# Two searches alternated on VectorE, and two groups of a weighted sum placed elsewhere, in a two-layer mixer and expert trunk

## The chip, the cores and the metric

The kernel runs on one core of one Trainium2 chip. The metric is the device time of one execution in microseconds (us); lower is better. The time before is the median of three runs, 2620.67 us (2619.61 to 2624.93).

## The reference

Two layers of a trunk are applied to 128 context ("prompt") tokens and to 256 latent ("sample") tokens, all 1024 wide, in fp32. A layer normalises, projects to four mixers (a Mamba-2 scan, a gated delta rule, a Fourier mix, windowed attention), projects back, and then adds a product-key expert layer (PEER). This case is about that last part:

```python
q = (xt @ w_q).reshape(t, 8, 2, 128)
s = einsum('thpc,hpkc->thpk', q, sub_keys)          # 8 heads x 2 halves x 128 keys
s_top, i_top = lax.top_k(s, 16)                      # 16 best keys of each half
cand = s_top[:, :, 0, :, None] + s_top[:, :, 1, None, :]
best, pos = lax.top_k(cand, 16)                      # 16 best pairs of each head
idx = take_along_axis(i_top0 * 128 + i_top1, pos)    # 128 experts per token
act = gelu(einsum('ted,td->te', u_tab[idx], x))      # u rows
out = einsum('te,ted->td', softmax(best) * act, v_tab[idx])   # v rows
```

So each token draws 128 rows of 4 KB from the table u, and the same 128 from the table v.

## The kernel before

**Units.** A unit is one group of tokens in one layer, in this order: unit 0 prompt, layer 0 (one tile of 128 tokens); unit 1 sample, layer 0 (two tiles); unit 2 prompt, layer 1; unit 3 sample, layer 1. Each goes through the mixing stages norm, proj, intra, scan, fnet, att, out, query, topk, and then through its expert rows.

**Rows.** GpSimd gathers expert rows by indirect DMA (L561): one transfer brings one slot (one of 128 experts) of 128 tokens, 128 rows of 4 KB, into one of 12 buffers of `ring`. It goes in one fixed order through all 1536 transfers, waits for `idx_ready` ahead of a tile's u rows, for `idxT_copied` ahead of its v rows, and for the buffer to be used. A u row is multiplied and summed by a custom instruction of VectorE (L2001); a v row is weighted and summed by TensorE into `pv` (the matmuls `pv<-sb_ring,sb_wcol`, L584), four rows being one group.

**Order.** Each engine's instructions are written in one order. While unit u goes through its mixing stages, the rows of unit u − 1 are put in between as side items. `SAMPLE_WEAVE` (for units 1 and 3) and `PROMPT_WEAVE` say how many groups of four rows follow each point of a stage; `gap(u, stage, point)` writes them. What is left is written at the unit's end (drain).

**Query.** TensorE makes 16 column blocks of q, each with a point for side items behind it, and after blocks 4, 8, 12 and at the end the scores of one quarter (two heads). ScalarE copies them out of PSUM (`s_copied`, semaphore act_tail) into `dec` (first tile) and `cv` (second tile). VectorE takes quarter after quarter (`st_query`, L1890). It waits for the quarter's scores and finds the 16 best keys of each list (`top16`, L1874): MAX8, FIND_INDEX8, MATCH_REPLACE8, MAX8, FIND_INDEX8, over 4 lists (prompt) or 8 (sample), L1877 to L1886, and a cast (L1900). Then `quarter` (L1904) adds up the 72 candidate cells of each head (L1912 to L1916), searches them with the same `top16` over 2 or 4 heads, decodes the positions (L1922 to L1931), marks, multiplies and sums (L1941 to L1949) and writes expert numbers (L1953). Between dependent groups VectorE waits for its own semaphore dve_step, since its instructions overlap. `st_topk` copies the numbers (L1962, idx_ready), and a transpose on TensorE gives `idxT` (L1969).

**Weight blocks** of 1 MB come on SyncE's queue, each when the buffer's last use is over.

Of the kernel before, what the change touches and what calls it, by code (L numbers as in the profile page):

```python
# [79 lines left out]
def constants():  # L80
# [59 lines left out]
SAMPLE_WEAVE = {  # L140
    "norm1": ([1], 1), "proj": ([1, 1, 0, 1, 1, 0, 1, 0, 1, 0, 0, 1, 0, 1, 0, 1, 0, 1, 0], 1),
    "intra0": ([1, 1, 0, 1, 1, 1, 1, 1, 1, 0], 0), "intra1": ([1, 1, 0, 1, 1, 1, 0, 1, 1, 0], 0),
    "scan": ([1, 0, 0, 1, 0, 0, 1, 0], 0), "fnet": ([], 1), "attp": ([1, 1], 0), "att0": ([0, 2, 0], 0), "att1": ([0, 2, 0], 0), "out": ([0, 0, 0, 1, 0, 0, 1], 0),
    "query": ([3] + [0, 1, 1, 1] * 2 + [1, 1, 1, 1] * 2, 1), "topk0": ([5], 0), "topk1": ([1], 0)}
FIRST_WEAVE = {
    "intra0": ({k: 1 for k in range(10)}, 1), "scan": ({6: 1, 7: 2}, 2), "fnet": ({}, 1), "attp": ({0: 2}, 1),
    "att0": ({0: 1, 1: 1, 2: 1}, 1), "out": ({3: 4}, 0), "query": ({0: 4}, 8), "topk0": ({}, 0)}
# [121 lines left out]
def build(nc, a, outs, seen):  # L269
# [3 lines left out]
    _, CW, _ = constants()  # L273
# [7 lines left out]
    with ExitStack() as ctx:  # L281
# [1235 lines left out]
        def _(dve):  # L1517
            step, stepped = stepper("dve_step")
            tt, ts, stt = dve.tensor_tensor, dve.tensor_scalar, dve.scalar_tensor_tensor
# [352 lines left out]

            def top16(rows, n, vals, idx):

                for lo in (0, 8):
                    for r in range(n):
                        last = dve.max(vals(r)[:, lo:lo + 8], rows(r))  # L1877
                    last.then_inc(*step())
                    dve.wait_ge(*stepped())
                    for r in range(n):  # L1880
                        last = dve.max_index(idx(r)[:, lo:lo + 8], vals(r)[:, lo:lo + 8], rows(r))  # L1881
                    last.then_inc(*step())
                    dve.wait_ge(*stepped())
                    if lo == 0:
                        for r in range(n):
                            last = dve.match_replace(rows(r), vals(r)[:, 0:8], rows(r), -3.0e38)  # L1886
                        last.then_inc(*step())
                        dve.wait_ge(*stepped())

            def st_query(u):  # L1890
                g, l, nt, NC, c0 = dims(u)
                norm(u, 1)
                scr = [dec[:, :, :, :].rearrange("p a b c -> p (a b c)").rearrange("p (a b) -> p a b", b=P),
                       cv[:, 0:8, :].rearrange("p a b -> p (a b)").rearrange("p (a b) -> p a b", b=P)]
                for k in range(4):
                    gap(u, "query", 4 * k + 4)
                    for i in range(nt):
                        dve.wait_ge(*done("s_copied", (u, i, k)))
                    top16(lambda r: scr[r // 4][:, 4 * k + r % 4, :], 4 * nt, lambda r: v16[:, k, r, :], lambda r: i16u[:, r, :])
                    dve.tensor_copy(i16f[:, k, 0:4 * nt, :], i16u[:, 0:4 * nt, :]).then_inc(*step())  # L1900
                    dve.wait_ge(*stepped())
                    quarter(u, k)

            def quarter(u, k):  # L1904

                nt = dims(u)[2]
                nh = 2 * nt
                v = v16[:, k, 0:2 * nh, :].rearrange("p (h t) e -> p h t e", t=2)
                num = i16f[:, k, 0:2 * nh, :].rearrange("p (h t) e -> p h t e", t=2)
                for a0, a1, width, at in CELLS:  # L1910
                    rows = a1 - a0
                    last = tt(cand[:, 0:nh, at:at + rows * width].rearrange("p h (a b) -> p h a b", b=width),  # L1912
                              bc2(v[:, :, 0, a0:a1], width),
                              v[:, :, 1, 0:width].unsqueeze(2).to_broadcast((P, nh, rows, width)), ALU.add)
                dve.tensor_copy(rise[:, 0:nh, 0:1], num[:, :, 0, 0:1])
                last = tt(rise[:, 0:nh, 1:16], num[:, :, 0, 1:16], num[:, :, 0, 0:15], ALU.subtract)  # L1916
                last.then_inc(*step())
                dve.wait_ge(*stepped())
                top16(lambda r: cand[:, r, :], nh, lambda r: best[:, k, r, :], lambda r: pos[:, 1, 16 * r:16 * r + 16])

                n = 16 * nh
                ts(pos[:, 0, 0:n], pos[:, 1, 0:n], float(CELLS[1][3]), None, ALU.is_ge).then_inc(*step())  # L1922
                dve.wait_ge(*stepped())
                for _, _, _, at in CELLS[2:]:
                    stt(pos[:, 0, 0:n], pos[:, 1, 0:n], float(at), pos[:, 0, 0:n], ALU.is_ge, ALU.add).then_inc(*step())
                    dve.wait_ge(*stepped())
                tt(pos[:, 0, 0:n], c15[:, 0:1].to_broadcast((P, n)), pos[:, 0, 0:n], ALU.logical_shift_right).then_inc(*step())
                dve.wait_ge(*stepped())
                tt(pos[:, 2, 0:n], pos[:, 1, 0:n], pos[:, 0, 0:n], ALU.bitwise_and).then_inc(*step())
                dve.wait_ge(*stepped())  # L1930
                dve.tensor_copy(posf[:, :, 0:n], pos[:, 1:3, 0:n]).then_inc(*step())  # L1931
                dve.wait_ge(*stepped())

                for s in range(2):
                    eq = big_at(4096, 4, 16, 16)[:, 0:nh]
                    at = posf[:, s, 0:n].rearrange("p (h s) -> p h s", s=16)
                    out = hexp[:, s, 0:n].rearrange("p (h s) -> p h s", s=16)
                    mark, of, pick = ((con("cell_rows"), rise[:, 0:nh, :], ALU.is_ge), (con("iota16"), num[:, :, 1, :], ALU.is_equal))[s]
                    halves = ((slice(0, 8), 8), (slice(8, 16), 16))
                    for z, m in halves:  # L1940
                        last = tt(eq[:, :, z, 0:m], bc2(at[:, :, z], m), bc1(bc1(mark[:, 0:m], 8), nh), pick)  # L1941
                    last.then_inc(*step())
                    dve.wait_ge(*stepped())
                    for z, m in halves:
                        last = tt(eq[:, :, z, 0:m], eq[:, :, z, 0:m], of[:, :, 0:m].unsqueeze(2).to_broadcast((P, nh, 8, m)), ALU.mult)
                    last.then_inc(*step())
                    dve.wait_ge(*stepped())
                    for z, m in halves:
                        last = dve.tensor_reduce(out[:, :, z], eq[:, :, z, 0:m], AX_X, ALU.add)  # L1949
                    last.then_inc(*step())  # L1950
                    dve.wait_ge(*stepped())
# [160 lines left out]
```

## Time and profile before

| | |
|---|---|
| median of three runs | 2620.67 us |
| profiled execution: its time, its span | 2637.35 us, 2635.6 us |
| TensorE matmul busy | 1741.6 us (66%) |
| VectorE busy | 1563.3 us (59%) |
| GpSimd busy | 1452.5 us (55%) |
| DMA | 959.35 MB, mean 364 GB/s |
| of it GpSimd's gathers (q0) | 805.40 MB in 768 + 768 transfers, 77.1% of the engines' span |
| idx_ready of units 0, 1, 2, 3 (L1962) | 293.01, 772.08, 1448.09, 1978.12 us |

The page cuts the span in 40 slices of 66 us; a digit is the busy share in tenths:

```profile
DVE  2314899851689999931108279981499999900000
PEclk8989799878996555589999999978995555599999
DMA  9488599766999999999999989866999999999999
GB/s 395 160 326 319 219 421 345 259 227 235 405 410 420 420 420 420 420 361 412 403 415 420 388 330 375 286 226 231 376 411 381 420 420 420 420 420 419 412 420 371
```

Times in the trace are from the span's start. A row of a timeline has start, duration, engine, line, operation, output and input, count, and in brackets the idle time before it with what ended it. Where rows of one kind are merged the duration is that of all of them together; since instructions overlap, a row may start before the one ahead of it has ended. DVE is VectorE, PE TensorE, ACT ScalarE, POOL GpSimd.

### The profile page before, as it was taken

The page shows a single profiled execution, that of the slowest core. Times are in us where ns is not written, and L with a number is a line of the kernel's source. Part 1 is how long each engine was busy: PE and PEld are TensorE (multiplying, and loading weights), DVE is VectorE, ACT ScalarE, POOL GpSimd, SP SyncE. Part 2 cuts the span into 40 slices and gives each one's busy share as a digit, 9 for nine tenths or more (in the row PEclk, how much of TensorE's full clock was granted, in tenths as well). Part 3 has the DMA queues.
Part 4 walks back from the last instruction along what each step waited for, and adds up shares of the span by engine and source line. Part 5 has one row for each costly group of instructions (what it writes and reads, how often), then busy time and mean ns, then how long its engine had stood idle before and what let it go on. Part 6 is the DMA issues. An engine that isn't in the chain of part 4 may idle for free.

```text
span 2635.6 us, 27950 instructions
## 1 busy us (share of the span) xinstructions
PE 1741.6 (66%) x10250; PEld 1070.4 (41%) x10250; DVE 1563.3 (59%) x4010; ACT 372.9 (14%) x917; POOL 1452.5 (55%) x1540
## 2 busy tenths in 40 slices
PE   6979598778984011079888699868991000088888
PEld 5858477746634011044244188746641000011111
DVE  2314899851689999931108279981499999900000
ACT  3322132121111000010111132211110000000000
POOL 0000455443566676757765645443567777777775
PEclk8989799878996555589999999978995555599999
DMA  9488599766999999999999989866999999999999
GB/s 395 160 326 319 219 421 345 259 227 235 405 410 420 420 420 420 420 361 412 403 415 420 388 330 375 286 226 231 376 411 381 420 420 420 420 420 419 412 420 371
DMA packets 249495, 959.35 MB, mean 364 GB/s; under 512 B 32400, under 2 KB 33680, under 8 KB 231568
## 3 DMA queue, kind: packets, MB, share of 16 engines
q0 software_dynamic: 221184, 805.40, 77.1%
q1 hardware_dynamic: 19584, 142.62, 13.6%
q10 hardware_dynamic: 8592, 9.56, 1.0%
q8 instruction: 82, 1.34, 0.2%
q14 instruction: 53, 0.43, 0.0%
HBM read 955.11 MB, written 2.36 MB: 363 GB/s over the span
## 4 chain that ended last, share of the span: by engine, by line
POOL 26%; PE 24%; DVE 23%; DMA 13%; issue 10%; ACT 2%; ACTq 0%; SPq 0%; POOLq 0%; DVEq 0%
POOL sb_ring L561 26%; PE pb L584 18%; DVE sb_ring L2001 10%; DMA sb_ring<-in_peer_v,sb_idxT 6%; DMA sb_ring<-in_peer_u,sb_idxu 5%; PE pv L584 5%; DMA sb_wring<-in_w_in_blocks 1%; PE pb L587 1%; DVE sb_i16u L1881 1%; DVE sb_big L1572 1%; ACT sb_big L1127 1%; DMA sb_ring<-in_w_mod_blocks 1%; DVE sb_xe L1877 1%; ACT sb_hT L1127 1%; DVE sb_big L1694 1%
## 5 line engine op out<-in xcount | busy, mean ns | idle before, releaser
L561 POOL DMA_INDIRECT sb_ring<-in_peer_u,sb_idxu x768 | 724.7, 944 | 698.7 <-DVE sb_idxT L1969 293.7
L561 POOL DMA_INDIRECT sb_ring<-in_peer_v,sb_idxT x768 | 727.6, 947 | 469.8 <-issue 210.2
L2001 DVE CUSTOM_DVE_ANT_0 sb_ring<-sb_ring,pv 128x1024 f32<-128x1024 f32 x768 | 907.7, 1218 | 29.9 <-DMA sb_ring<-in_peer_u,sb_idxu 22.9
L584 PE MATMUL pv<-sb_ring,sb_wcol 128*32 128x512 f32 x3072 | 645.7, 616 | 75.5 <-DMA sb_ring<-in_peer_v,sb_idxT 67.3
L584 PE MATMUL pb<-sb_hT,sb_wring 128*128 128x256 f32 (+1 forms) x1920 | 372.3, 354 | 49.8 <-ACT sb_big L1127 26.4
L584 PEld LDWEIGHTS pb<-sb_hT,sb_wring 128*128 128x128 f32 x1920 | 319.5, 201 | 122.8 <-issue 73.5
L584 PEld LDWEIGHTS pv<-sb_ring,sb_wcol 128*32 128x32 f32 x3072 | 125.1, 110 | 542.4 <-DMA sb_ring<-in_peer_v,sb_idxT 367.5
L587 PE MATMUL pb<-sb_cst,sb_dots 128*128 128x128 f32 x6 | 2.4, 402 | 409.6 <-DVE sb_dots L2007 409.6
L584 PE MATMUL pb<-sb_big 128*128 128x128 f32 (+1 forms) x1696 | 202.7, 281 | 17.7 <-DVE sb_big L1690 14.2
L584 PEld LDWEIGHTS pb<-sb_big 128*128 128x128 f32 (+1 forms) x1696 | 192.4, 192 | 32.5 <-DVE sb_big L1690 18.0
L2038 DVE TENSOR_TENSOR sb_big<-pv,sb_big 128x512 f32<-128x512 f32 x4 | 2.7, 687 | 318.0 <-PE pv L584 318.0
L587 PEld LDWEIGHTS pb<-sb_cst,sb_dots 128*128 128x128 f32 x6 | 1.0, 160 | 412.2 <-DVE sb_dots L2007 412.2
L1127 ACT ACTIVATE sb_big<-pb 128x256 f32<-128x256 f32 (+3 forms) x192 | 72.9, 393 | 494.0 <-PE pb L584 473.0
L584 PE MATMUL pb<-sb_big,sb_cst 128*128 128x256 f32 (+5 forms) x232 | 49.4, 410 | 107.2 <-ACT sb_cinP L1127 44.1
L584 PE MATMUL pb<-sb_wring,sb_hT 128*128 128x256 f32 x352 | 82.9, 394 | 28.6 <-DVE sb_cv L1568 26.5
L1870 DVE SCALAR_TENSOR_TENSOR sb_xT<-pb,sb_modT,sb_xT 128x128 f32<-128x128 f32 (+1 forms) x32 | 13.3, 417 | 137.6 <-PE pb L584 137.6
L1877 DVE MAX8 sb_xe<-sb_dec 128x8 f32<-128x128 f32 x128 | 27.8, 279 | 106.7 <-ACT sb_cv L1127 65.3
L584 PEld LDWEIGHTS pb<-sb_big,sb_cst 128*128 128x128 f32 (+2 forms) x232 | 38.0, 224 | 117.3 <-ACT sb_big L1127 71.9
L584 PEld LDWEIGHTS pb<-sb_wring,sb_hT 128*128 128x128 f32 x352 | 69.0, 198 | 40.5 <-issue 27.5
L1690 DVE COPY_PREDICATED sb_big<-sb_lvl,pb 128x256 f32<-128x256 uint8 x60 | 29.5, 491 | 69.6 <-PE pb L584 69.6
L1127 ACT ACT_TABLE_LOAD x54 | 69.3, 1283 | 6.7 <-DVE sb_epsc L1527 4.1
L2001 DVE DVE_READ_ACCUMULATOR2_ANT sb_dots<- 128x1 f32 x768 | 63.1, 82 | 0.0
(240 smaller groups left out, 1690.0 us busy)
## 6 DMA issues: line engine op xcount, KB each, us to landing
sb_ring<-in_w_mod_blocks SPq DMA_DIRECT2D x38, 1024.0 KB, 7.0
sb_wring<-in_w_in_blocks SPq DMA_DIRECT2D x34, 1024.0 KB, 7.8
sb_wring<-in_w_q_blocks SPq DMA_DIRECT2D x26, 1024.0 KB, 8.0
sb_wring<-in_w_out_blocks SPq DMA_DIRECT2D x14, 1024.0 KB, 7.7
sb_ring<-in_peer_u,sb_idxu POOLq DMA_INDIRECT x768, 10.2
sb_ring<-in_peer_v,sb_idxT POOLq DMA_INDIRECT x768, 8.1
sb_wring<-in_w_mod_blocks SPq DMA_DIRECT2D x10, 1024.0 KB, 7.2
sb_ring<-in_w_in_blocks SPq DMA_DIRECT2D x6, 1024.0 KB, 14.3
```

The lines of the kernel that those rows point to most:

```text
L561: pool.indirect_dma_start(ring[:, j, :], None, a["tab_" + kind][l_of(q)], bass.IndirectOffsetOnAxis(ap=of, axis=0)).then_inc(rows_in[j], 16)
L584: return nc.tensor.matmul(out, lhsT, rhs, start=start, stop=stop)
L587: return nc.tensor.transpose(out, in_, ident[0:in_.shape[0], 0:in_.shape[0]])
L1127: return nc.scalar.activation(out, in_, f, **kw)
L1572: last = stt(y, cin[:, k % 2, n:n + NC], convT[:, k, n:n + 1], y, ALU.mult, ALU.add)
L1690: dve.copy_predicated(bit_columns(x, lv, d), bit_columns(bc1(lvl[:, 1 - d, lv, :], 4), lv, d), bit_columns(heads_of(pb[:, 2 + d, :]), lv, ...
L1694: dve.copy_predicated(bit_columns(xt, lv, 1 - d), bit_columns(bc1(lvl[:, d, lv, :], 4), lv, 1 - d), bit_columns(heads_of(pb[:, 4 + d, :]), ...
L1870: stt(x, pb[:, 4 + j % 2, 0:NC], modT[:, l, 16 + j, g:g + 1], x, ALU.mult, ALU.add) \
L1877: last = dve.max(vals(r)[:, lo:lo + 8], rows(r))
L1881: last = dve.max_index(idx(r)[:, lo:lo + 8], vals(r)[:, lo:lo + 8], rows(r))
L2001: dve.tensor_tensor_reduce(out=row, in0=row, in1=pv[:, :, :].rearrange("p a b -> p (a b)"), scale=1.0, scalar=0.0, op0=ALU.mult, op1=ALU.a ...
L2038: tt(scaled, pv[:, k, :], gaterow[:, o], ALU.mult).then_inc(*step())
```

## The change

`top16`, `lists` (the list search, a new function) and `quarter` become generators that yield after each instruction. `st_query` runs the list search of quarter 0 alone, and then writes an instruction of `quarter(k)` and one of `lists(k + 1)` in turn. Waits on dve_step stand ahead of the instruction that needs them, and the marks, products and sums of the two halves wait each for its own half. In `SAMPLE_WEAVE` two v groups leave the point in topk0 and stand at two points of out.

```diff
-    ... "out": ([0, 0, 0, 1, 0, 0, 1], 0),
-    ... "topk0": ([5], 0), "topk1": ([1], 0)}
+    ... "out": ([0, 1, 0, 1, 0, 1, 1], 0),
+    ... "topk0": ([3], 0), "topk1": ([1], 0)}
...
                 for lo in (0, 8):
                     for r in range(n):
-                        last = dve.max(vals(r)[:, lo:lo + 8], rows(r))
-                    last.then_inc(*step())
-                    dve.wait_ge(*stepped())
+                        counted(dve.max(vals(r)[:, lo:lo + 8], rows(r)), r)
+                        found = stepped()
+                        yield
+                    dve.wait_ge(*found)
...
             def st_query(u):
                 g, l, nt, NC, c0 = dims(u)
                 norm(u, 1)
+                for _ in lists(u, 0):
+                    pass
+                for k in range(4):
+                    ahead = lists(u, k + 1) if k < 3 else iter(())
+                    for _ in quarter(u, k):
+                        next(ahead, None)
+                    for _ in ahead:
+                        pass
+
+            def lists(u, k):
...
-                for k in range(4):
-                    gap(u, "query", 4 * k + 4)
-                    for i in range(nt):
-                        dve.wait_ge(*done("s_copied", (u, i, k)))
-                    top16(...)
-                    dve.tensor_copy(i16f[:, k, 0:4 * nt, :], i16u[:, 0:4 * nt, :]).then_inc(*step())
-                    dve.wait_ge(*stepped())
-                    quarter(u, k)
+                gap(u, "query", 4 * k + 4)
+                for i in range(nt):
+                    dve.wait_ge(*done("s_copied", (u, i, k)))
+                yield from top16(...)
+                dve.tensor_copy(i16f[:, k, 0:4 * nt, :], i16u[:, 0:4 * nt, :]).then_inc(*step())
+                dve.wait_ge(*stepped())
...
-                tt(pos[:, 2, 0:n], pos[:, 1, 0:n], pos[:, 0, 0:n], ALU.bitwise_and).then_inc(*step())
-                dve.wait_ge(*stepped())
+                made = stepped()
+                yield
+                dve.wait_ge(*made)
...
+                    marked = []
                     for z, m in halves:
-                        last = tt(eq[:, :, z, 0:m], bc2(at[:, :, z], m), bc1(bc1(mark[:, 0:m], 8), nh), pick)
-                    last.then_inc(*step())
-                    dve.wait_ge(*stepped())
+                        tt(eq[:, :, z, 0:m], bc2(at[:, :, z], m), bc1(bc1(mark[:, 0:m], 8), nh), pick).then_inc(*step())
+                        marked.append(stepped())
+                        yield
+                    times = []
+                    for (z, m), made in zip(halves, marked):
+                        dve.wait_ge(*made)
...
```

VectorE, the query of a sample unit, from the cast that ends the first list search (sb_xe holds the best scores of the lists, sb_tok the candidates), before:

```order
L1900 CAST sb_ke<-sb_i16u 128x128 [waits dve_step]
L1912 TENSOR_TENSOR sb_tok<-sb_xe 128x4x16 [waits dve_step]
L1912 TENSOR_TENSOR sb_tok<-sb_xe 128x4x24
L1912 TENSOR_TENSOR sb_tok<-sb_xe 128x4x16 x2
L1915 COPY sb_tok<-sb_ke 128x4
L1916 TENSOR_TENSOR sb_tok<-sb_ke 128x4x15
L1877 MAX sb_tok<-sb_tok 128x8 [waits dve_step]
```

The second list search there begins behind the whole quarter:

```order
L1949 TENSOR_REDUCE sb_tok<-sb_big 128x4x8 [waits dve_step]
L1949 TENSOR_REDUCE sb_tok<-sb_big 128x4x8
L1953 SCALAR_TENSOR_TENSOR sb_tok<-sb_tok 128x2x32 [waits dve_step]
L1877 MAX sb_xe<-sb_dec 128x8 [waits act_tail]
L1877 MAX sb_xe<-sb_dec 128x8 x3
```

The same place of VectorE in the changed kernel, from the same cast:

```order
L1917 CAST sb_ke<-sb_i16u 128x128 [waits dve_step]
L1928 TENSOR_TENSOR sb_tok<-sb_xe 128x4x16 [waits dve_step]
L1928 TENSOR_TENSOR sb_tok<-sb_xe 128x4x24
L1928 TENSOR_TENSOR sb_tok<-sb_xe 128x4x16 x2
L1931 COPY sb_tok<-sb_ke 128x4
L1932 TENSOR_TENSOR sb_tok<-sb_ke 128x4x15
L1880 MAX sb_xe<-sb_dec 128x8 [waits act_tail]
L1880 MAX sb_tok<-sb_tok 128x8 [waits dve_step]
L1880 MAX sb_xe<-sb_dec 128x8
L1880 MAX sb_tok<-sb_tok 128x8
L1880 MAX sb_xe<-sb_dec 128x8
L1880 MAX sb_tok<-sb_tok 128x8
```

The wait for ScalarE's copy of the second quarter's scores (act_tail) now stands behind the six cell instructions, ahead of the candidate search of the first quarter.

TensorE, the output projection of a sample unit (`pb<-sb_hT,sb_wring` is the projection, `pv<-sb_ring,sb_wcol` x8 one v group):

```order
-L584 MATMUL pb<-sb_hT,sb_wring 128x256 x32
-L584 MATMUL pv<-sb_ring,sb_wcol 32x512 x8
-L584 MATMUL pb<-sb_hT,sb_wring 128x256 x24
+L584 MATMUL pb<-sb_hT,sb_wring 128x256 x16
+L584 MATMUL pv<-sb_ring,sb_wcol 32x512 x8
+L584 MATMUL pb<-sb_hT,sb_wring 128x256 x16
+L584 MATMUL pv<-sb_ring,sb_wcol 32x512 x8
+L584 MATMUL pb<-sb_hT,sb_wring 128x256 x16
+L584 MATMUL pv<-sb_ring,sb_wcol 32x512 x8
+L584 MATMUL pb<-sb_hT,sb_wring 128x256 x8
```

Four groups stand in the projection in place of two (the fourth is behind these rows in both). TensorE, the end of the same unit's query, ahead of the transpose of the expert numbers (`sb_cst,sb_tok`):

```order
 L587 MATMUL pb<-sb_cst,sb_hT 128x128 x16
-L584 MATMUL pv<-sb_ring,sb_wcol 32x512 x48
+L584 MATMUL pv<-sb_ring,sb_wcol 32x512 x32
 L587 MATMUL pb<-sb_cst,sb_tok 128x128
 L584 MATMUL pv<-sb_ring,sb_wcol 32x512 x8
```

Four groups instead of six stand there. Within the query nothing moves on TensorE or ScalarE.

## Rows read from the trace of the kernel before

**Rows 1.** Busy time by stretch: length, engines' busy time, PEclk, DMA share, GB/s.

```profile
594.00:660.00 66.00, 58.61 (x291) 43.30 (x294) 8.33 (x11) 11.17 (x20) 20.13 (x21) 0.88 0.66 236
660.00:726.00 66.00, 66.00 (x399) 43.76 (x392) 46.40 (x251) 8.33 (x22) 39.45 (x41) 1.00 1.01 405
792.00:1122.00 330.00, 57.49 (x301) 51.92 (x301) 309.34 (x557) 25.56 (x63) 229.98 (x246) 0.58 1.03 420
1986.00:2310.00 324.00, 7.40 (x46) 6.50 (x46) 315.98 (x529) 6.64 (x15) 244.55 (x261) 0.51 1.03 419
```

**Rows 2.** First new transfers and last old rows of units 1 and 3.

```profile
776.97 1.90 PE L584 MATMUL pv<-sb_ring,sb_wcol 128*32 128x512 f32 x10 [0.18 <-DMA sb_ring<-in_peer_v,sb_idxT]
...
772.57 0.93 POOL L561 DMA_INDIRECT sb_ring<-in_peer_u,sb_idxu  x1 [4.80 <-DVE sb_gatew L1965]
...
1978.62 0.93 POOL L561 DMA_INDIRECT sb_ring<-in_peer_u,sb_idxu  x1 [5.86 <-DVE sb_gatew L1965]
...
1978.00:1980.00 2.00, 1.86 (x13) 0.64 (x17) 1.74 (x9) 0.31 (x1) 1.08 (x2) 0.80 0.00 0
1980.00:1982.00 2.00, 1.70 (x9) 0.18 (x1) 0.49 (x4) 0.31 (x1) 1.70 (x2) 0.50 0.84 238
```

**Rows 3.** Timeline of VectorE in the query of unit 1.

```profile
677.95 0.87 DVE L1877 MAX8 sb_xe<-sb_dec 128x8 f32<-128x128 f32 x4 [33.33 <-ACT sb_cv L1127]
...
688.22 0.66 DVE L1912 TENSOR_TENSOR sb_tok<-sb_xe 128x64 f32<-128x64 f32 x4
...
689.12 0.64 DVE L1877 MAX8 sb_tok<-sb_tok 128x8 f32<-128x72 f32 x4
...
771.82 0.22 DVE L1953 SCALAR_TENSOR_TENSOR sb_tok<-sb_tok 128x64 f32<-128x64 f32 x1
```

**Rows 4.** ScalarE's score copies, units 1 and 3, and the end of unit 3's query.

```profile
699.00 0.60 ACT L1127 ACTIVATE sb_cv<-pb 128x512 f32<-128x512 f32 x1 [0.30 <-PE pb L584]
...
722.81 0.60 ACT L1127 ACTIVATE sb_cv<-pb 128x512 f32<-128x512 f32 x1 [0.30 <-PE pb L584]
...
1928.79 0.60 ACT L1127 ACTIVATE sb_cv<-pb 128x512 f32<-128x512 f32 x1 [0.30 <-PE pb L584]
...
1977.86 0.23 DVE L1953 SCALAR_TENSOR_TENSOR sb_tok<-sb_tok 128x64 f32<-128x64 f32 x1
```

**Rows 5.** VectorE, timeline: dependent and independent neighbours, and two u rows.

```profile
235.80 0.87 DVE L1877 MAX8 sb_xe<-sb_dec 128x8 f32<-128x128 f32 x4 [18.78 <-ACT sb_dec L1127]
236.70 0.09 DVE L1881 MATCH_VALUE_LOAD sb_i16u<-sb_xe,sb_dec 128x8 f32 x1
236.78 0.28 DVE L1881 FIND_INDEX8 sb_i16u<-sb_xe,sb_dec 128x8 uint32<-128x128 f32 x1
236.98 0.07 DVE L1881 MATCH_VALUE_LOAD sb_i16u<-sb_xe,sb_dec 128x8 f32 x1
...
1990.36 1.22 DVE L2001 CUSTOM_DVE_ANT_0 sb_ring<-sb_ring,pv 128x1024 f32<-128x1024 f32 x1
...
1991.50 1.22 DVE L2001 CUSTOM_DVE_ANT_0 sb_ring<-sb_ring,pv 128x1024 f32<-128x1024 f32 x1
```

**Rows 6.** Unit 0's query: VectorE's cells and end, ScalarE's second copy.

```profile
241.37 0.51 DVE L1912 TENSOR_TENSOR sb_tok<-sb_xe 128x32 f32<-128x32 f32 x4
...
242.09 0.37 DVE L1877 MAX8 sb_tok<-sb_tok 128x8 f32<-128x72 f32 x2
...
243.21 0.60 ACT L1127 ACTIVATE sb_dec<-pb 128x512 f32<-128x512 f32 x1 [0.62 <-PE pb L584]
...
292.12 0.19 DVE L1953 SCALAR_TENSOR_TENSOR sb_tok<-sb_tok 128x32 f32<-128x32 f32 x1
```

**Rows 7.** TensorE in the output projection of unit 1.

```profile
600.38 14.05 PE L584 MATMUL pb<-sb_hT,sb_wring 128*128 128x256 f32 x64 [0.73 <-ACT sb_hT L1127]
614.36 1.92 PE L584 MATMUL pv<-sb_ring,sb_wcol 128*32 128x512 f32 x16
616.21 10.63 PE L584 MATMUL pb<-sb_hT,sb_wring 128*128 128x256 f32 x48
```

More of the change, by code:

```diff
@@ L142 @@
     "intra0": ([1, 1, 0, 1, 1, 1, 1, 1, 1, 0], 0), "intra1": ([1, 1, 0, 1, 1, 1, 0, 1, 1, 0], 0),
-    "scan": ([1, 0, 0, 1, 0, 0, 1, 0], 0), "fnet": ([], 1), "attp": ([1, 1], 0), "att0": ([0, 2, 0], 0), "att1": ([0, 2, 0], 0), "out": ([0, 0, 0, 1, 0, 0, 1], 0),
-    "query": ([3] + [0, 1, 1, 1] * 2 + [1, 1, 1, 1] * 2, 1), "topk0": ([5], 0), "topk1": ([1], 0)}
+    "scan": ([1, 0, 0, 1, 0, 0, 1, 0], 0), "fnet": ([], 1), "attp": ([1, 1], 0), "att0": ([0, 2, 0], 0), "att1": ([0, 2, 0], 0), "out": ([0, 1, 0, 1, 0, 1, 1], 0),
+    "query": ([3] + [0, 1, 1, 1] * 2 + [1, 1, 1, 1] * 2, 1), "topk0": ([3], 0), "topk1": ([1], 0)}
 FIRST_WEAVE = {
@@ L1873, in top16, with counted @@
             def top16(rows, n, vals, idx):
+                def counted(op, r):
+                    return op.then_inc(*step()) if r == n - 1 else op
                 for lo in (0, 8):
                     for r in range(n):
-                        last = dve.max(vals(r)[:, lo:lo + 8], rows(r))
-                    last.then_inc(*step())
-                    dve.wait_ge(*stepped())
+                        counted(dve.max(vals(r)[:, lo:lo + 8], rows(r)), r)
+                        found = stepped()
+                        yield
+                    dve.wait_ge(*found)
                     for r in range(n):
-                        last = dve.max_index(idx(r)[:, lo:lo + 8], vals(r)[:, lo:lo + 8], rows(r))
-                    last.then_inc(*step())
-                    dve.wait_ge(*stepped())
+                        counted(dve.max_index(idx(r)[:, lo:lo + 8], vals(r)[:, lo:lo + 8], rows(r)), r)
+                        found = stepped()
+                        yield
+                    dve.wait_ge(*found)
                     if lo == 0:
                         for r in range(n):
-                            last = dve.match_replace(rows(r), vals(r)[:, 0:8], rows(r), -3.0e38)
-                        last.then_inc(*step())
-                        dve.wait_ge(*stepped())
+                            counted(dve.match_replace(rows(r), vals(r)[:, 0:8], rows(r), -3.0e38), r)
+                            found = stepped()
+                            yield
+                        dve.wait_ge(*found)
             def st_query(u):
@@ L1892, in st_query @@
                 norm(u, 1)
+                for _ in lists(u, 0):
[7 more added lines that the diff above has]
+            def lists(u, k):
+                nt = dims(u)[2]
                 scr = [dec[:, :, :, :].rearrange("p a b c -> p (a b c)").rearrange("p (a b) -> p a b", b=P),
                        cv[:, 0:8, :].rearrange("p a b -> p (a b)").rearrange("p (a b) -> p a b", b=P)]
-                for k in range(4):
-                    gap(u, "query", 4 * k + 4)
-                    for i in range(nt):
-                        dve.wait_ge(*done("s_copied", (u, i, k)))
-                    top16(lambda r: scr[r // 4][:, 4 * k + r % 4, :], 4 * nt, lambda r: v16[:, k, r, :], lambda r: i16u[:, r, :])
-                    dve.tensor_copy(i16f[:, k, 0:4 * nt, :], i16u[:, 0:4 * nt, :]).then_inc(*step())
-                    dve.wait_ge(*stepped())
-                    quarter(u, k)
+                gap(u, "query", 4 * k + 4)
+                for i in range(nt):
+                    dve.wait_ge(*done("s_copied", (u, i, k)))
+                yield from top16(lambda r: scr[r // 4][:, 4 * k + r % 4, :], 4 * nt, lambda r: v16[:, k, r, :], lambda r: i16u[:, r, :])
+                dve.tensor_copy(i16f[:, k, 0:4 * nt, :], i16u[:, 0:4 * nt, :]).then_inc(*step())
+                dve.wait_ge(*stepped())
             def quarter(u, k):
@@ L1911, in quarter @@
                     rows = a1 - a0
-                    last = tt(cand[:, 0:nh, at:at + rows * width].rearrange("p h (a b) -> p h a b", b=width),
-                              bc2(v[:, :, 0, a0:a1], width),
-                              v[:, :, 1, 0:width].unsqueeze(2).to_broadcast((P, nh, rows, width)), ALU.add)
+                    tt(cand[:, 0:nh, at:at + rows * width].rearrange("p h (a b) -> p h a b", b=width),
+                       bc2(v[:, :, 0, a0:a1], width),
+                       v[:, :, 1, 0:width].unsqueeze(2).to_broadcast((P, nh, rows, width)), ALU.add)
@@ L1915, in quarter @@
                 dve.tensor_copy(rise[:, 0:nh, 0:1], num[:, :, 0, 0:1])
[L1916 to L1919, printed above, removed]
+                tt(rise[:, 0:nh, 1:16], num[:, :, 0, 1:16], num[:, :, 0, 0:15], ALU.subtract).then_inc(*step())
+                made = stepped()
@@ L1921, in quarter @@
+                yield
+                dve.wait_ge(*made)
+                yield from top16(lambda r: cand[:, r, :], nh, lambda r: best[:, k, r, :], lambda r: pos[:, 1, 16 * r:16 * r + 16])
                 n = 16 * nh
                 ts(pos[:, 0, 0:n], pos[:, 1, 0:n], float(CELLS[1][3]), None, ALU.is_ge).then_inc(*step())
-                dve.wait_ge(*stepped())
+                made = stepped()
+                yield
                 for _, _, _, at in CELLS[2:]:
+                    dve.wait_ge(*made)
@@ L1925, in quarter @@
                     stt(pos[:, 0, 0:n], pos[:, 1, 0:n], float(at), pos[:, 0, 0:n], ALU.is_ge, ALU.add).then_inc(*step())
-                    dve.wait_ge(*stepped())
+                    made = stepped()
+                    yield
+                dve.wait_ge(*made)
                 tt(pos[:, 0, 0:n], c15[:, 0:1].to_broadcast((P, n)), pos[:, 0, 0:n], ALU.logical_shift_right).then_inc(*step())
-                dve.wait_ge(*stepped())
+                made = stepped()
+                yield
+                dve.wait_ge(*made)
@@ L1929, in quarter @@
                 tt(pos[:, 2, 0:n], pos[:, 1, 0:n], pos[:, 0, 0:n], ALU.bitwise_and).then_inc(*step())
-                dve.wait_ge(*stepped())
+                made = stepped()
+                yield
+                dve.wait_ge(*made)
                 dve.tensor_copy(posf[:, :, 0:n], pos[:, 1:3, 0:n]).then_inc(*step())
-                dve.wait_ge(*stepped())
+                made = stepped()
+                yield
+                dve.wait_ge(*made)
                 for s in range(2):
@@ L1939, in quarter @@
                     halves = ((slice(0, 8), 8), (slice(8, 16), 16))
+                    marked = []
                     for z, m in halves:
-                        last = tt(eq[:, :, z, 0:m], bc2(at[:, :, z], m), bc1(bc1(mark[:, 0:m], 8), nh), pick)
[L1942 to L1951, printed above, removed]
+                        tt(eq[:, :, z, 0:m], bc2(at[:, :, z], m), bc1(bc1(mark[:, 0:m], 8), nh), pick).then_inc(*step())
+                        marked.append(stepped())
+                        yield
+                    times = []
+                    for (z, m), made in zip(halves, marked):
+                        dve.wait_ge(*made)
+                        tt(eq[:, :, z, 0:m], eq[:, :, z, 0:m], of[:, :, 0:m].unsqueeze(2).to_broadcast((P, nh, 8, m)), ALU.mult) \
+                            .then_inc(*step())
+                        times.append(stepped())
+                        yield
+                    for (z, m), made in zip(halves, times):
+                        dve.wait_ge(*made)
+                        dve.tensor_reduce(out[:, :, z], eq[:, :, z, 0:m], AX_X, ALU.add).then_inc(*step())
+                        made = stepped()
+                        yield
+                    dve.wait_ge(*made)
                 two = hexp[:, :, 0:n].rearrange("p s (i h) -> p s i h", i=nt)
```

## The prediction

> **What bounds the kernel now.** I read the 40 slices of the page first. The DMA engines move 400 to 420 GB/s over long stretches and far less in four places: the start, and the mixing stages of unit 0 and of the two sample units (1 and 3). I then read busy time by stage, the timelines of the query stages, and the waits of GpSimd's queue.
>
> A transfer of gathered rows is 128 rows of 4 KB: the page's 805.40 MB over 768 + 768 gathers is 0.524 MB, at 420 GB/s 1.25 us. Where there are such transfers to make, DMA sets the pace: 420 GB/s from 792 to 1122 us, 419 from 1986 to 2310 [rows 1]. In the output projection of a sample unit it moves 236 GB/s, since the transfers wait for buffers; in its query stage TensorE is busy for 66.00 of 66 us [rows 1]. So the time is three query stages, each ended by the list of experts (idx_ready) on which new transfers wait, and DMA-bound stretches between them. GpSimd waited for it in every one: in unit 1 for 4.80 us, with transfers of the old rows still under way (the last waits of TensorE for them end at 776.97), and in unit 3 for 5.86 us, with DMA at 0 GB/s just before [rows 2].
>
> VectorE in a query stage of a sample unit: from the first MAX8 (677.95) to the end of L1953 in the fourth quarter (772.04) are 94.1 us, 23.5 per quarter, without an idle us. Of them the list search is 10.3 (677.95 to 688.22), the candidate cells 0.9 (to 689.12), the rest of the quarter 12.3 [rows 3]. Unit 0 needs (292.31 − 235.80) / 4 = 14.1 per quarter: list 5.6, cells 0.7, rest 7.8 [rows 5, 6].
>
> **What the change removes.** After each group of like instructions VectorE waits for its own semaphore. In such a place the next instruction starts 0.03 us after the end (MAX8 ends at 236.67, the load starts at 236.70); without a dependence it starts 0.08 before the end (FIND_INDEX8 ends at 237.06, next load at 236.98). So one dependence costs 0.11 us [rows 5]. A semaphore signal and a satisfied wait on every instruction don't undo the overlap: the custom instructions of L2001 carry both, and the one at 1991.50 starts 0.08 before the end of that of 1990.36 [rows 5]. A quarter with its list has 24 such places (5 + 1 in the list, 1 + 5 + 6 before the marks, 6 in them). Interleaved, 22 go in a sample unit, 21 in a prompt unit, whose list runs out early; the last quarter has no list beside it and loses 4, by its finer waits. A sample unit's interleaved part is thus 23.5 − 0.9 − 22 × 0.11 = 20.2 instead of 22.6, unit 0's 14.1 − 0.7 − 21 × 0.11 = 11.1 instead of 13.4. Were nothing to wait, a query would gain about 70 × 0.11 = 7.7 us.
>
> The Trainium skill (VectorE: DVE Perf Modes, The DRAIN you can't avoid) speaks against this: it holds that the pipeline empties after every operation and that a semaphore after each costs nothing extra. By that rule the gain per dependence is 0, and the sum would be that of the second rival below. The trace shows 0.11 [rows 5], on small instructions, so I go by the row.
>
> **What it adds: a wait moved ahead.** The first MAX8 of list k+1 waits for the copies of its scores (ScalarE, act_tail). Before, it stands behind the whole of quarter k; now it stands behind the cells alone, with all the rest of quarter k behind it in VectorE's queue. Those copies come when TensorE has made them, and TensorE is full.
> - Unit 1: copies end at 699.60 and 723.41 [rows 4]. VectorE is through the cells of quarter 0 at 689.1 and stands until 699.7. Interleaved part to 719.9, cells to 720.8, again a wait until 723.5 (0.1 after the copy). From there 20.2 + 0.9 + 20.2 + 0.9 + 11.9 (the last quarter's 12.3 − 0.44) ends at 777.6, against 772.04: +5.6 us. The fourth list's scores are there in time, since before they didn't hold it either.
> - Unit 3: the third copy ends at 1929.39 [rows 4], so the end is 1929.5 + 54.1 = 1983.6, against 1978.09: +5.5 us.
> - Unit 0: the second copy ends at 243.81 [rows 6], the cells at 242.09. From 243.9: 3 × 11.1 + 3 × 0.7 + 7.4 (7.8 − 0.44) = 42.8, ends at 286.7, against 292.31: −5.6 us. Nothing but VectorE holds idx_ready there, and the mixing of unit 1 stands behind this query in VectorE's order, so all of it counts.
> - Unit 2: hidden. Its experts are wanted only when unit 1's rows are through; a few us cost nothing.
>
> **The two moved v groups.** Each is 4 rows: 1.9 us of TensorE and 5 us of DMA. In the output projection TensorE runs without a gap (600.38 + 14.05, then a group of 1.92, then the next block at 616.21 [rows 7]), so two more groups there push everything behind by 3.8 us in units 1 and 3. They let DMA run 8 rows = 10 us ahead, in a stretch where it has room (236 of 420 GB/s). But the gain is only real if idx_ready comes as early. It comes later: in unit 1 by 5.6 + 3.8 = 9.4 us, first new transfer issued at 772.57 + 9.4 = 782.0, flowing 1.7 later (in unit 3 it was issued at 1978.62 and DMA, at 0 until 1980, was busy for 0.84 of the next 2 us [rows 2]). Old rows are through at 777.0 − 10 + 3.8 = 770.8, so DMA idles 13 us and the stream is shifted by 783.7 − 777.0 = +6.7. In unit 3 DMA already stood still, so the shift is the whole 5.5 + 3.8 = +9.3.
>
> **Sum.** −5.6 + 6.7 + 9.3 = +10.4 us. What follows each query is DMA-bound or a chain that moves with it, so I take nothing back. The profiled execution took 2637.35 (span 2635.6), so 2647.8 by its own time; the median of the runs shown is 2620.67, 16.7 lower, and with the same shift I predict 2631.
>
> **Bounds.** Per dependence: 0.11 above (the whole difference of the rows), 0 below, and I take 0.11, since the L2001 rows carry both signal and wait. At 0: unit 0 ends at 243.9 + 3 × 13.4 + 3 × 0.7 + 7.8 = 294.0 (+1.7); unit 1 at 723.5 + 22.6 + 0.9 + 22.6 + 0.9 + 12.3 = 782.8 (+10.8, stream +11.9); unit 3 +10.7 + 3.8 = +14.5; in all +28.1. Interleaving could also lose something where unlike instructions follow one another; within a quarter such a pair is never independent but for L1912 to L1915, so a few us above that are open. Moved groups: 0 below, if the projection has slack that I don't see (7.6 less), 2.9 us each above, the length of such a group at half clock (about 4 more).
>
> **Rivals.**
> - Faster, as VectorE's time alone would have it: if scores came before the cells end, nothing waited, and each query gained its 7.7. Unit 0 then gives −7.4; idx_ready in units 1 and 3 comes 7.7 − 3.8 = 3.9 earlier, and as DMA has its old rows done by 770.8 it starts new ones at 772.57 − 3.9 + 1.7 = 770.4, a shift of −6.2; unit 3 −3.9. Sum −17.5: 2603. It decides from copies that come 10.5 us earlier than they do [rows 4] with TensorE full [rows 1]; against it. Chance 0.13.
> - No overlap gained by interleaving: +28.1, 2649. The rows on L2001 speak against it. Chance 0.1.
> - The projection takes the two groups for nothing: +10.4 − 7.6 = +2.8, 2623. TensorE's rows speak against it, but the gaps at its two ends could take some. Chance 0.13.
> - The change isn't what it says: the order shows that it is.
>
> **How the numbers follow.** My forecast, with +6 to +20 for gains between 0.11 and about 0.05, has 0.57; the rest, 0.07, is for DMA that catches up later in a gap behind unit 1 (1122 to 1188 us). Faster and slower are meant by over 0.2%, 5.2 us, about what a measurement can tell. Slower: 0.57 + 0.1 + part of the rest = 0.71; same: 0.13 and some of the rest, 0.16; faster 0.13. The range 2617 to 2645 takes in the third rival and gains down to 0.04 per dependence, and leaves out the first two, with some 0.2.
>
> **What would show it.** In the profile after: VectorE idle for about 10 us at the first MAX8 of the second list in units 1 and 3, ended by ScalarE's copy, 2 to 3 at the third list, and about 2 in unit 0; an interleaved part of 20.2 us; the first new u transfer later by some 4 us in unit 1 (9.4 less the 5.6 of unit 0), with GpSimd waiting about 20 us instead of 5; DMA at 0 for about 13 us in unit 1, and about 19 in unit 3 (4 before). I am wrong if score copies come earlier relative to the query's start, if parts of 22.6 stay 22.6, or if VectorE doesn't stand at the moved wait.

## The result and the profile after

The changed kernel takes 2632.8 us (median of 8 runs, 2629.13 to 2643.43) against 2621.68 (8 runs): the ratio is 1.0047, with a 95% interval of 1.003 to 1.0063. It is slower by 12 us (8 to 17); 10.4 was forecast. Its profiled execution took 2643.43 us, span 2641.6.

Single executions differ by some us in stages that the change doesn't touch: the query of unit 0 began at 228.62 us after and at 235.80 before. So I compare stages by their own length, and sums by the timed runs.

| from the first MAX8 of a query to idx_ready, us | before | predicted | after |
|---|---|---|---|
| unit 0 | 57.2 | 51.6 | 50.6 |
| unit 1 | 94.1 | 99.7 | 98.8 |
| unit 3 | 94.2 | 99.7 | 99.1 |
| wait of GpSimd's queue for idx_ready, units 1 and 3 | 4.8, 5.9 | about 20 | 19.0, 20.3 |

**The moved wait.** Timeline of VectorE and of ScalarE in the query of unit 1, changed kernel (the rows of before are in [rows 3] and [rows 4]); times of all rows are from the span's start, columns as in the rows ahead of the prediction:

```profile
666.52 0.87 DVE L1880 MAX8 sb_xe<-sb_dec 128x8 f32<-128x128 f32 x4 [32.02 <-ACT sb_cv L1127]
...
677.46 0.21 DVE L1932 TENSOR_TENSOR sb_tok<-sb_ke 128x60 f32<-128x60 f32 x1
687.58 0.60 ACT L1127 ACTIVATE sb_cv<-pb 128x512 f32<-128x512 f32 x1 [0.29 <-PE pb L584]
688.28 0.29 DVE L1880 MAX8 sb_xe<-sb_dec 128x8 f32<-128x128 f32 x1 [10.61 <-ACT sb_cv L1127]
...
707.76 0.23 DVE L1917 CAST sb_ke<-sb_i16u 128x128 f32<-128x128 uint32 x1
...
712.08 0.29 DVE L1880 MAX8 sb_xe<-sb_dec 128x8 f32<-128x128 f32 x1 [3.19 <-ACT sb_cv L1127]
...
765.05 0.23 DVE L1986 SCALAR_TENSOR_TENSOR sb_tok<-sb_tok 128x64 f32<-128x64 f32 x1
```

VectorE is through the cells at 677.67 and stands for 10.61 us until the second quarter's scores are copied (687.58 + 0.60), with the candidate search of the first quarter behind the wait. At the third list it stands for 3.19 us. Before, VectorE stood at neither place: the scores were there when it came. The interleaved part runs from 688.28 to 707.99 (707.76 + 0.23), 19.7 us, where one after the other took 22.6.

**What alternating gains.** VectorE, timeline, the first instructions of that part:

```profile
688.49 0.22 DVE L1880 MAX8 sb_tok<-sb_tok 128x8 f32<-128x72 f32 x1
688.62 0.28 DVE L1880 MAX8 sb_xe<-sb_dec 128x8 f32<-128x128 f32 x1
688.82 0.22 DVE L1880 MAX8 sb_tok<-sb_tok 128x8 f32<-128x72 f32 x1
...
689.61 0.28 DVE L1880 MAX8 sb_xe<-sb_cv 128x8 f32<-128x128 f32 x1
689.80 0.07 DVE L1885 MATCH_VALUE_LOAD sb_pos<-sb_tok 128x8 f32 x1
```

Each MAX8 starts 0.08 to 0.09 us before the end of the one ahead of it (688.62 + 0.28 = 688.90, next at 688.82), and so does the load behind one, which is of another kind and carries a wait (689.61 + 0.28 = 689.89, the load at 689.80). That is the spacing of independent neighbours in [rows 5]. (22.6 − 19.7) / 22 = 0.13 us per dependence.

**The new transfers.** GpSimd, timeline, units 1 and 3, and busy time by stretch (length; PE, PEld, DVE, ACT, POOL busy; PEclk; DMA share; GB/s), changed kernel:

```profile
765.80 0.94 POOL L561 DMA_INDIRECT sb_ring<-in_peer_u,sb_idxu  x1 [19.02 <-DVE sb_gatew L1998]
...
1984.04 0.94 POOL L561 DMA_INDIRECT sb_ring<-in_peer_u,sb_idxu  x1 [20.34 <-DVE sb_gatew L1998]
...
594.00:660.00 66.00, 60.02 (x331) 39.09 (x320) 6.95 (x8) 9.56 (x18) 34.98 (x36) 0.95 0.91 336
660.00:726.00 66.00, 66.00 (x397) 44.10 (x394) 45.30 (x284) 8.35 (x22) 39.55 (x41) 1.00 1.02 411
583.63:666.52 82.89, 76.91 (x405) 52.80 (x406) 7.91 (x10) 11.25 (x23) 38.74 (x40) 0.93 0.81 302
755.00:767.00 12.00, 1.67 (x9) 0.58 (x13) 11.35 (x47) 0.31 (x1) 0.94 (x1) 0.52 0.00 0
1968.00:1985.00 17.00, 1.44 (x9) 0.56 (x13) 16.24 (x76) 0.31 (x1) 0.94 (x1) 0.58 0.00 0
1994.00:2310.00 316.00, 7.66 (x40) 7.42 (x40) 309.56 (x512) 6.05 (x10) 238.78 (x254) 0.51 1.03 420
```

Compared with [rows 2], GpSimd waits for 19.02 and 20.34 us in place of 4.80 and 5.86. The 336 GB/s from 594 to 660 us can't be held against the 236 of [rows 1]: the query begins 11.4 us earlier in this execution, and the window holds that much more of it. From the projection's first pass to the first MAX8 of the query, the row from 583.63 to 666.52 is to be compared with this one of the kernel before:

```profile
600.38:677.95 77.57, 71.59 (x373) 51.34 (x374) 7.91 (x11) 11.13 (x21) 31.15 (x32) 0.93 0.73 274
```

GpSimd issues 40 transfers there in place of 32, at 302 GB/s in place of 274. Those eight rows fetched ahead come back as a hole: DMA is at 0 from 755 to 767 us and from 1968 to 1985, nearly all of it with VectorE alone at work. The prediction had about 13 and 19 us. In the query TensorE is full as before, and after idx_ready DMA runs at its 420.

**The projection.** TensorE, timeline, unit 1, changed kernel, where [rows 7] had one group of 1.92 us between 64 and 48 matmul passes:

```profile
592.95 1.93 PE L584 MATMUL pv<-sb_ring,sb_wcol 128*32 128x512 f32 x16
594.81 7.17 PE L584 MATMUL pb<-sb_hT,sb_wring 128*128 128x256 f32 x32
601.91 1.92 PE L584 MATMUL pv<-sb_ring,sb_wcol 128*32 128x512 f32 x16
...
618.23 3.72 PE L584 MATMUL pb<-sb_hT,sb_wring 128*128 128x256 f32 x16
624.47 5.41 PE L584 MATMUL pb<-sb_big,sb_cst 128*128 128x256 f32 x16 [2.52 <-ACT sb_big L1127]
```

TensorE has no gap before its wait at 621.95. From the first residual addition (L1870) to the reciprocal behind it (L1550) are 40.8 us in unit 1 and 39.1 in unit 3; without the moved groups (unit 3 before, and both units of e1_alternate_only) it is 35.0. So the groups cost 4.1 us. Unit 1 has another 1.7, in which the sums of squares (the last row) took 5.41 instead of 3.72 us; but unit 1 of the kernel before, without the moved groups, had slow sums too (5.14 us, and 36.4 for the stretch), so this part is not the groups' for certain.

### The profile page after: what moved, and what is told of

The parts are those of the page before. It is cut to its first block, busy times and chain, and to the rows that moved or that the text cites. A ratio compares the mean times of both kernels' runs of the same rounds, so it can differ in the third digit from the quotient of the medians.

```text
span 2641.6 us, 27956 instructions
## 1 busy us (share of the span) xinstructions
PE 1735.6 (66%) x10250; PEld 1072.5 (41%) x10250; DVE 1538.7 (58%) x4010; ACT 372.9 (14%) x917; POOL 1457.6 (55%) x1540
## 4 chain that ended last, share of the span: by engine, by line
POOL 27%; PE 26%; DVE 21%; DMA 12%; issue 10%; ACT 3%; ACTq 1%; SPq 0%; POOLq 0%; DVEq 0%
POOL sb_ring L561 27%; PE pb L584 20%; DVE sb_ring L2034 9%; PE pv L584 5%; DMA sb_ring<-in_peer_u,sb_idxu 5%; DMA sb_ring<-in_peer_v,sb_idxT 5%; ACT sb_big L1127 1%; DMA sb_wring<-in_w_in_blocks 1%; DVE sb_big L1572 1%; DVE sb_i16u L1885 1%; PE pb L587 1%; DMA sb_ring<-in_w_mod_blocks 1%; ACT sb_hT L1127 1%; DVE sb_xe L1880 1%; DVE sb_big L1969 1%
## 5 line engine op out<-in xcount | busy, mean ns | idle before, releaser
L584 PE MATMUL pv<-sb_ring,sb_wcol 128*32 128x512 f32 x3072 | 635.4, 618 | 71.8 <-DMA sb_ring<-in_peer_v,sb_idxT 63.1
L584 PE MATMUL pb<-sb_hT,sb_wring 128*128 128x256 f32 (+1 forms) x1920 | 383.9, 361 | 48.6 <-ACT sb_big L1127 26.0
L584 PEld LDWEIGHTS pb<-sb_hT,sb_wring 128*128 128x128 f32 x1920 | 327.4, 206 | 127.0 <-issue 74.5
L1880 DVE MAX8 sb_xe<-sb_dec 128x8 f32<-128x128 f32 x128 | 34.1, 282 | 146.9 <-ACT sb_cv L1127 93.3
L1870 DVE SCALAR_TENSOR_TENSOR sb_xT<-pb,sb_modT,sb_xT 128x128 f32<-128x128 f32 (+1 forms) x32 | 13.3, 417 | 148.1 <-PE pb L584 148.1
L584 PEld LDWEIGHTS pb<-sb_wring,sb_hT 128*128 128x128 f32 x352 | 69.6, 200 | 39.1 <-issue 27.6
## 6 DMA issues: line engine op xcount, KB each, us to landing
sb_ring<-in_peer_u,sb_idxu POOLq DMA_INDIRECT x768, 10.2
```

The lines of the kernel that those rows point to most:

```text
L584: return nc.tensor.matmul(out, lhsT, rhs, start=start, stop=stop)
L1870: stt(x, pb[:, 4 + j % 2, 0:NC], modT[:, l, 16 + j, g:g + 1], x, ALU.mult, ALU.add) \
L1880: counted(dve.max(vals(r)[:, lo:lo + 8], rows(r)), r)
```

## Experiments

Theory: three independent terms, the dependences that alternating hides (gain), the scores that VectorE then waits for (loss in sample units), the groups in a full TensorE (loss, partly covered in unit 1). Rivals: alternating itself gains nothing; or the groups are free and everything is the searches.

**The searches alone (e1_alternate_only).** The changed kernel with the old table:

```diff
-    ... "out": ([0, 1, 0, 1, 0, 1, 1], 0),
-    ... "topk0": ([3], 0), "topk1": ([1], 0)}
+    ... "out": ([0, 0, 0, 1, 0, 0, 1], 0),
+    ... "topk0": ([5], 0), "topk1": ([1], 0)}
```

> The searches alternate as in the changed kernel, the two v groups stay where they were. Theory of the moved wait: unit 0's query 6 us shorter; in unit 1 idx_ready 5.6 us later against the query's start, but old rows still flow until 777.0, so the stream is late by only 772.57 + 5.6 + 1.7 - 777.0 = 2.9 us; unit 3 +5.5. In all +2.4 us against the kernel before. If alternating gained nothing per dependence: +1.7 + 8.1 + 10.7 = +20 us. If nothing waited for scores: -7.4, 0, and -3.6 in unit 3 (old rows are through at 1976.7): -11 us.

Measured: 1.0004 of before (0.9987 to 1.0021), +1 us. Queries of 50.6, 98.8 and 99.1 us, as in the changed kernel. GpSimd waits 8.61 and 9.86 us for the later idx_ready. No gain at all per dependence (+20 us) and no wait (−11) are both out.

**The groups alone (e2_groups_only).** The kernel before with the new table, the reverse of the diff above.

> The kernel before with the two v groups moved from topk0 to out, searches as before. Theory that the projection has no room for them: unit 1's stream late by 3.8 + 1.7 + 772.57 - 777.0 = 1.1 us, unit 3 by 3.8: +4.9 us in all. If the projection took them for nothing: -2.7 in unit 1, 0 in unit 3: -2.7 us.

Measured: 1.0037 (1.0022 to 1.0053), +10 us (6 to 14). Queries stay at 57.2, 93.7 and 94.0. GpSimd, timeline, this kernel:

```profile
770.66 0.94 POOL L561 DMA_INDIRECT sb_ring<-in_peer_u,sb_idxu  x1 [13.89 <-DVE sb_gatew L1965]
...
1978.48 0.94 POOL L561 DMA_INDIRECT sb_ring<-in_peer_u,sb_idxu  x1 [15.76 <-DVE sb_gatew L1965]
```

The waits grow by 9 and 10 us from 4.80 and 5.86: rows fetched 10 us ahead only lengthen the wait for a list that comes no earlier. The groups are not free, and they look dearer than I had them: the forecast of 4.9 lies just below the interval. The stage lengths above give 4.1 to 5.8 us per unit, 8.2 to 11.6 for both, less 2.7 in unit 1 for transfers that were under way before: 5.5 to 8.9.

**The wait taken away (e6_no_late_scores).** In the changed kernel:

```diff
-                for i in range(nt):
-                    dve.wait_ge(*done("s_copied", (u, i, k)))
-                yield from top16(lambda r: scr[r // 4][:, 4 * k + r % 4, :], ...)
+                of = max(k - 1, 0) if nt == 2 else k
+                for i in range(nt):
+                    dve.wait_ge(*done("s_copied", (u, i, of)))
+                yield from top16(lambda r: scr[r // 4][:, 4 * of + r % 4, :], ...)
```

> The changed kernel, but in the sample units list search k+1 reads the scores of quarter k (which are there) in place of those of quarter k+1, so that the moved wait never waits; the instructions and their sizes are the same, and the experts chosen are others. Theory of the moved wait: each sample query ends 7.7 us earlier than before against its start, less 3.8 for the groups: -7.4 - 6.2 - 3.9 = -17.5 us against the kernel before, no idle VectorE in the queries of units 1 and 3. If the wait isn't what costs, the time stays that of the changed kernel, +11 us.

Measured: 0.9933 (0.9915 to 0.9951), −18 us. Waits of VectorE between 640 and 760 us of this kernel (in total, times, longest), and below them those of the changed kernel between 640 and 770:

```profile
DVE sb_xe L1880 <- ACT sb_cv L1127: 32.0, 1, 32.0
```

```profile
DVE sb_xe L1880 <- ACT sb_cv L1127: 45.8, 3, 32.0
```

The 32.0 us ahead of the first list stand in both; the changed kernel's other two waits, 13.8 us together, are gone, and the sample queries take 85.0 and 84.7 us instead of 98.8 and 99.1. That is 30 us between two kernels with the same instructions, with other experts gathered. The other experts are not the reason: from idx_ready of unit 1 to the first MAX8 of unit 2 are 616.3 us here and 616.3 in the changed kernel, and from idx_ready of unit 3 to the end of the span 657.4 and 658.1. This run gives the price of the wait, and its −18 agrees with the first rival's sum of −17.5, for a case that the kernel can't have.

**Prompt units alone, sample units alone (e3_prompt_only, e7_sample_only).** The table is the old one. For e3, ahead of the alternating loop (for e7 the same with nt == 1):

```diff
+                if nt == 2:
+                    for k in range(4):
+                        for _ in lists(u, k):
+                            pass
+                        for _ in quarter(u, k):
+                            pass
+                    return
```

> Searches alternate in units 0 and 2 alone; in the sample units list and quarter follow one another (with the finer waits of the marks, 4 dependences less per quarter); v groups as before. Theory of the moved wait: unit 0 -6, unit 1 nothing (DMA is busy with old rows until 777.0), unit 3 16 x 0.11 = -1.8: -7.8 us. If unit 0's gain were given back in the mixing of unit 1: -2 us.

Measured: 0.9963 (0.9948 to 0.9979), −10 us. Unit 0's query takes 50.6 us, those of units 1 and 3 92.0 and 92.1, 2.1 less than before by the finer waits.

> Searches alternate in units 1 and 3 alone, prompt units one after the other; v groups as before. Theory of the moved wait: unit 1's stream +2.2 (idx_ready 4.7 later against the query's start, less 2.7 of slack, plus rounding), unit 3 +4.9: +7 us against the kernel before. If alternating were as good here as in the prompt units: -6.6 per query less what old rows hold back, -4 us or less.

Measured: 1.0019 (1.0007 to 1.003), +5 us. Queries of units 1 and 3: 98.6 and 98.8. Unit 0's takes 55.2, 2.0 less than before, since its waits are the finer ones too; the forecast of +7 had left that out. The two runs together separate what e1_alternate_only summed: the same edit gains in unit 0 and loses in units 1 and 3. Their sum is −5, but it holds the finer waits in addition (2.1 in unit 3 of e3, 2.0 in unit 0 of e7); without them it is −1, against the +1 measured, well within the intervals (±3 to ±5).

**Hiding dependences without a later input (e4_half_waits).** From e3_prompt_only; in top16 each half of the rows waits for its own half of the step before:

```diff
                     for r in range(n):
-                        counted(dve.max_index(...), r)
-                        found = stepped()
+                        need(found, r)
+                        put(dve.max_index(...), r, named)
                         yield
...
```

At r = 0 and at r = n/2 `need` waits for that half of the step before; `put` signals at r = n/2 − 1 and at r = n − 1.

> Searches alternate in units 0 and 2 alone; v groups as before; and in every top16 each half of the rows waits for its own half of the step before, so that a dependence always has some instructions between. In a sample unit 14 of 24 dependences per quarter go without waiting for later scores. Theory: unit 0 -6.6 as measured and up to 1 more; sample queries 94.1 - 4 x 14 x 0.12 = 87.4, held back to about 89.5 by the third quarter's scores; unit 1 gives nothing (old rows flow until 777.0), unit 3 at most 3.6: -11 us. If the dependences between halves still cost, the time is that of e3_prompt_only, -9.7.

Measured: 0.9957 (0.9941 to 0.9974), −11 us. Queries of 49.9, 89.5 and 89.4 us. VectorE, timeline, third list of unit 1:

```profile
699.02 0.87 DVE L1891 MAX8 sb_xe<-sb_dec 128x8 f32<-128x128 f32 x4 [1.81 <-ACT sb_cv L1127]
```

and GpSimd, timeline, first new transfer of unit 3:

```profile
1948.63 0.93 POOL L561 DMA_INDIRECT sb_ring<-in_peer_u,sb_idxu  x1 [0.60 <-DVE sb_gatew L2016]
```

The one wait left in that query is 1.81 us, that for the third quarter's scores. GpSimd waits for 0.60 us in unit 3 and no longer for idx_ready in unit 1, so here VectorE has stopped to set the pace. This version beats both kernels: the one before by 0.4%, the changed one by 0.9% if their ratios to the one before are divided. Against e3_prompt_only the median is 3 us lower, which the intervals don't tell apart. Only the stage lengths show that the halves hide anything: 89.4 and 89.5 us in place of 92.0 and 92.1, and 49.9 in place of 50.6.

**The same with the moved groups (e5_half_waits_groups).** e4_half_waits with the new table.

> e4_half_waits with the two v groups moved as in the changed kernel. Theory: the groups cost 4.1 to 5.8 us of the projection per unit (measured), and let old rows end 10 us earlier; unit 1's stream then hangs on idx_ready: 772.57 - 4.5 + 4.5 + 1.7 - 777.0 = -2.7, unit 3 -4.5 + 4.5 = 0: -7 - 2.7 = -10 us, within 3 us of e4_half_waits. If the groups are worth their 10 us of DMA: -20 us.

Measured: 0.9978 (0.9961 to 0.9995), −6 us. Waits for idx_ready 10.60 and 11.20 us. Its projections take 40.8 us in both units, those of e4_half_waits 36.7 and 35.0. The two ratios differ by 5 us, but by their intervals that is uncertain by 6, so the runs don't tell it from the 3 that I allowed, nor safely from nothing. What they do settle is the rival: −20, a gain of the 10 us of DMA, is out.

## Why the prediction held, and which of its terms missed

- **Unit 0 gains 5.6**: 6.6 measured (57.2 to 50.6). The dependence is worth more than 0.11 us: with the wait of 1.78 us for the second quarter's scores, 67 dependences gave 8.4, 0.125 each.
- **The moved wait costs 5.6 and 5.5**: 4.7 and 4.9, for the same reason; the last two interleaved parts and the last quarter are each shorter, the waits are as forecast (10.6, and 3.2 where 2.7 follows from a part of 20.2). e6_no_late_scores shows that these waits are the whole loss of the queries: without them, 85.0 and 84.7 us.
- **The gain per dependence**, rival with 28.1: out by e1_alternate_only; the rows decide for 0.12 to 0.13 us. The Trainium skill's rule (VectorE: DVE Perf Modes, The DRAIN you can't avoid), by which a semaphore after each operation costs nothing extra, does not hold for a wait on the instruction directly ahead, on these instructions of 0.2 to 0.7 us. Signals and waits that are already satisfied cost nothing here either, as the 0.08 us of overlap under them shows.
- **The groups cost 3.8 per unit**: this term was too small. It was taken from the length of a group, 1.9; the spacing of the residual additions in that stretch of the kernel before would have given it whole. There is 1.7 more where the sums of squares ran slow. The prediction's upper bound of 2.9 us per group, 5.8 for two, equals what unit 1 shows by luck: it was put there for groups at half clock, but the moved groups took 1.92 and 1.93 us, and it was the sums that ran slow. As a price of a group at half clock 2.9 was too small, too; one took 3.57 at a granted clock of 0.50 (last rows of this document). Timeline of VectorE, output projection of unit 1, kernel before:

```profile
611.01 0.48 DVE L1870 SCALAR_TENSOR_TENSOR sb_xT<-pb,sb_modT,sb_xT 128x256 f32<-128x256 f32 x1 [2.97 <-PE pb L584]
614.47 0.48 DVE L1870 SCALAR_TENSOR_TENSOR sb_xT<-pb,sb_modT,sb_xT 128x256 f32<-128x256 f32 x1 [2.97 <-PE pb L584]
619.97 0.48 DVE L1870 SCALAR_TENSOR_TENSOR sb_xT<-pb,sb_modT,sb_xT 128x256 f32<-128x256 f32 x1 [5.02 <-PE pb L584]
```

  An addition comes 3.46 us after the one before it, and 5.50 where a group stands between: 2.04 per group, 4.1 for two.
- **Stream late by 6.7 in unit 1, 9.3 in unit 3**: measured by parts, 4.7 + 4.1 − 2.7 = 6.1 and 4.9 + 4.1 = 9.0, and one slow sum of squares more. With −6.6 that makes +8.5 to +10.2, and the timed runs say 12 (8 to 17). The errors in the three terms went both ways, so that the sum comes near is in part luck: the gain was too small by 0.6 to 1.0 us in each of three queries, the loss too small by 0.3 to 2.0 per unit.
- **First new transfer of unit 1 some 4 us later**: it came at 765.80, 6.8 earlier than before. This sign can't be read from one pair of executions: unit 0's query began 7.2 earlier, and the stretch from idx_ready of unit 0 to the first MAX8 of unit 1 takes 376.0 to 384.9 us in the kernels with the old table, which have the same instructions there.
- **Unit 2 counts for nothing**: GpSimd didn't wait for its list. TensorE reached the transpose of it 42 us after the list was there (45 before). But it was not a few us saved that were hidden: its query became longer, 61.6 us in place of 57.8, since VectorE stood at all three moved waits, for 8.05, 3.40 and 1.39 us. So it isn't the prompt units that gain, but a query whose next scores are there in time or nearly so; unit 0 is the only one. The first of the three waits in VectorE's timeline, changed kernel:

```profile
1395.93 0.29 DVE L1880 MAX8 sb_xe<-sb_dec 128x8 f32<-128x128 f32 x1 [8.05 <-ACT sb_dec L1127]
```

- The rival with free groups falls by e2_groups_only, that with early scores by the waits of 10.61 and 3.19 us above.

What stays open is why the sums of squares run slow in some executions, and whether another place for the groups (the attention stages, say) would be cheaper; that wasn't tried.

## What to carry to other kernels

When two dependent chains are put together instruction by instruction, ask first when the second chain's input arrives: on an in-order engine its wait then holds the first chain as well. A dependence is hidden as well by splitting one chain's own rows in halves, which needs no later input. And work moved into a stretch with free bandwidth gains only if what ends the next stretch comes earlier; otherwise it lengthens the stage it was moved to, and the bandwidth comes back as an idle hole.

## What the runs showed of the hardware

The overlap of 0.08 us between independent VectorE instructions holds between unlike ones as well (MAX8 on 128 and on 72 elements, and a load behind a MAX8), with a satisfied wait on them. A wait on the instruction directly ahead costs 0.12 to 0.13 us against that.

TensorE's clock differed where I hadn't expected it to. Busy time by stretch, sums of squares of unit 1, changed kernel, and of unit 3, kernel before:

```profile
624.40:630.00 5.60, 5.53 (x20) 4.29 (x24) 0.00 (x0) 1.39 (x3) 0.00 (x0) 0.70 0.89 361
```

```profile
1843.50:1848.00 4.50, 4.44 (x24) 3.25 (x28) 0.17 (x1) 1.97 (x5) 0.00 (x0) 1.00 0.99 375
```

The granted clock was 0.70 on average over the first, between the levels of 1.2 and 2.4 GHz, and 1.00 in the second; ahead of both TensorE had been idle for 2.52 us. The 16 matmul passes took over 5 us in 6 of 8 profiled stages with the moved groups and in 2 of 10 without; that is a count, and no cause is shown. And after 13 us of idleness ahead of the transposes TensorE was at the lower level, with a granted clock of 0.50: in unit 1 of the changed kernel the v group there took 3.57 us, where one takes 1.92 in the projection:

```profile
765.00:769.00 4.00, 3.67 (x17) 0.78 (x17) 2.14 (x10) 0.62 (x2) 2.59 (x3) 0.50 0.34 94
765.33 0.47 PE L587 MATMUL pb<-sb_cst,sb_tok 128*128 128x128 f32 x1 [13.03 <-DVE sb_tok L1986]
765.73 3.57 PE L584 MATMUL pv<-sb_ring,sb_wcol 128*32 128x512 f32 x16
```
